# Two heads in one operand for the level products of a triangular inverse

## The edit

The two heads of a partition pair are put side by side in one operand. `y1` is one product for both heads (weights 64x128); its masked result is kept block diagonal over the heads, which needs the off-diagonal blocks zeroed by the mask and larger buffers, cleared at the start; `q0` takes weights of 128x64 and 64 moving columns, `q1` weights of 128x128 and 32 moving columns. There are 8 products of a kind in a level in place of 16, in two groups by `p` rather than by head, and `q1` stands in one block after `q0` rather than half of it between the `y1` products of the next level. The first level takes 8 products with 128 moving columns in place of 16 with 64. The work between the levels takes its PSUM from banks 6 and 7. The normalization of the first half moves to the last pair of chunks and partly to the last stage, and one of two groups of attention products moves there too; the loads of three gate chunks move behind the last level, and those of `ga` behind the normalization.

```diff
-        lev.append(((il // b) % 2 == 1) & (t // b == il // b - 1))
+        col = t % 32 // b * 2 * b + t % b
+        lev.append(((il // b) % 2 == 1) & (col // b == il // b - 1) & (t // 32 == i // RL))
...
+    def by_heads(ap, p):
+        return ap[:, P * p:P * p + P]
+    def stacked(ap, p, par):
+        return ap[:, P * p + 64 * par:P * p + 64 * par + 64]
+    def both_heads(l, p, par):
+        at = P * (2 * par + p % 2)
+        return y1s[l][p // 2][:, at:at + P]
...
-    groups = [(p, par) for p in range(RP) for par in range(2)]
+    groups = [[(p, par) for p in (2 * q, 2 * q + 1) for par in range(2)] for q in range(2)]
...
             # first_level
-                for p, par in groups:
-                    for hh in range(2):
-                        o = tile64(par ^ hh)
-                        last = nc.tensor.matmul(m.ps[tile64(par), rows_bank(n, hh), cell(p)], hx(x0, p, hh)[o], eye[o],
-                                                start=True, stop=True)
+                for p, par in groups[0] + groups[1]:
+                    at = P * (p % 2)
+                    last = nc.tensor.matmul(m.ps[tile64(par), FIRST_BANK + p // 2, at:at + P], stacked(x0, p, par),
+                                            m.const("ident"), start=True, stop=True)
...
-            def y1_product(i, l, hh, p, par):
+            def y1_product(i, l, p, par):
                 r = tile64(par)
-                return nc.tensor.matmul(m.ps[tile64(par ^ hh), rows_bank(i, hh), half_cell(p)],
-                                        mats_s[i % 3][r, par, hh, p, 64:128], blocks(hx(inv[i % 2], p, hh)[r], l, 0),
-                                        start=True, stop=True)
+                bank, cols = y1_place(p, par)
+                both = mats_s[i % 3][r, par, 1, p, :, :].rearrange("p h c -> p (h c)")
+                return nc.tensor.matmul(m.ps[:, bank, cols], both, blocks(by_heads(inv[i % 2], p)[r], l, 0), start=True, stop=True)
...
+            def q0_product(i, l, p, par):
+                bank, cols = q0_place(p)
+                return nc.tensor.matmul(m.ps[tile64(par), bank, cols], stacked(invt[i % 2], p, par),
+                                        blocks(both_heads(l, p, par), l, 0), start=True, stop=True)
+            def q1_product(i, l, p, par):
+                bank, cols = q1_place(l, p, par)
+                return nc.tensor.matmul(m.ps[:, bank, cols], both_heads(l, p, par),
+                                        blocks(stacked(invt[i % 2], p, par), l, 1), start=True, stop=True)
             def rows_of_level(i, l):
+                for q in range(2):
+                    if l == 1:
+                        pe.wait_ge(first_rows, 2 * i + q + 1)
+                        if i:
+                            pe.wait_ge(cols_grown, cols_count(i - 1, LAST, q))
+                    else:
+                        pe.wait_ge(rows_grown, rows_count(i, l - 1, q))
+                        if q:
+                            pe.wait_ge(cols_grown, cols_count(i, l - 1))
+                    for p, par in groups[q]:
+                        last = y1_product(i, l, p, par)
+                    last.then_inc(y1, 1)
             def growth_of_level(i, l):
                 ...
+                else:
+                    pe.wait_ge(cols_grown, cols_count(i, l - 1))
+                for q in range(2):
+                    pe.wait_ge(y1_masked, n + q + 1)
+                    for p, par in groups[q]:
+                        last = q0_product(i, l, p, par) if l < LAST else q1_product(i, l, p, par)
+                    last.then_inc(q0 if l < LAST else q1, 1)
+                if l < LAST:
+                    for p, par in groups[0] + groups[1]:
+                        last = q1_product(i, l, p, par)
+                    last.then_inc(q1, 1)
...
             # VectorE: the mask reads 256 columns in place of 128, the two adds of q1 become one of 256
+            def mask_level(i, l, q):
+                lv = compact(m.const("levels")[:, l * RL:(l + 1) * RL], l).unsqueeze(1).to_broadcast([P, RP, RL >> l, 1 << l])
                 ...
+                nc.vector.tensor_tensor(blocks(y1s[l][q], l, 0).rearrange("r (a n) s -> r a n s", a=RP),
+                                        y1_cells(q).rearrange("r a (n s) -> r a n s", s=1 << l), lv, ALU.mult).then_inc(y1_masked, 1)
...
             # last stage
-            for j in (2, 3):
+            for j in (1, 2, 3):
                 attention_product(pe, j)
...
+            for n in range(3):
+                gn.scale(dve, n)
+            gn.invert(dve, 3)
+            gn.scale(dve, 3)
```

More of the change, by code:

```diff
@@ L3112, in rwkv_scan @@
     gn = m.norm
-    mats_s = [w[:, 2048 * b + 2048:2048 * b + 4096].rearrange("p (d h a x) -> p d h a x", d=2, h=2, a=RP) for b in range(3)]
+    mats_s = [w[:, 2048 * b + 2048:2048 * b + 4096].rearrange("p (d x a h c) -> p d x a h c", d=2, h=2, x=2, a=RP) for b in range(3)]
     inv, invt = [t[:, 0:512], t[:, 1536:2048]], [t[:, 512:1024], t[:, 2048:2560]]
@@ L3117, in rwkv_scan @@
     x0 = t[:, 2816:3328]
-    y1s = [None, m.xtra[:, 0:512], m.xtra[:, 512:1024], m.xtra[:, 1024:1536], t[:, 1024:1536], t[:, 3328:3840]]
+    y1s_halves = [m.xtra[:, 0:512], m.xtra[:, 512:1024], m.xtra[:, 1024:1536], t[:, 1024:1536], t[:, 3328:3840],
+                  m.chunk(GB_AT[0], half(0)), m.chunk(GB_AT[0], half(1)), m.chunk(GB_AT[1], half(0)), m.chunk(GB_AT[1], half(1)),
+                  m.chunk(GB_AT[2], half(0))]
+    y1s = [None] + [y1s_halves[2 * l:2 * l + 2] for l in range(LEVELS - 1)]
     st = t[:, 2560:2816].rearrange("p (a v) -> p a v", a=RP)
@@ L3121, in rwkv_scan @@
     LAST = LEVELS - 1
-    COLS_BANK, U_BANK = 7, 4
+    U_BANK, FIRST_BANK = 4, 6
     eye = m.const("eye2")
@@ L3165, in products_bank @@
     def products_bank(n, par):
-        return 2 * (n % 2) if n else 2 + 2 * par
+        return FIRST_BANK if n or par == 0 else 2
     def keys_bank(n):
-        return 2 * (n % 2) if n else 6
+        return FIRST_BANK if n else 0
     def blocks(ap, l, q):
@@ L3177, in compact, with y1_place, y1_cells, q0_place @@
         return ap.rearrange("r (n s) -> r n s", s=1 << l)
[L3179 to L3194, removed]
+    def y1_place(p, par):
+        return 2 * (p // 2) + par, slice(256 * (p % 2), 256 * (p % 2) + 64)
+    def y1_cells(q):
+        return m.ps[:, 2 * q:2 * q + 2, :].rearrange("r d (g x) -> r (d g) x", g=2)[:, :, 0:64]
+    def q0_place(p):
+        return 2 * (p // 2), slice(64 * (p % 2), 64 * (p % 2) + 64)
+    def q1_place(l, p, par):
+        at = 32 * (2 * (p % 2) + par)
+        return (2 * (p // 2), slice(at, at + 32)) if l == LAST else (3, slice(P * (p // 2) + at, P * (p // 2) + at + 32))
+    def rows_count(i, l, q):
+        return 2 * ((LAST - 1) * i + l - 1) + q + 1
+    def cols_count(i, l, q=0):
+        return (LAST + 1) * i + l + q
     def chunk_cols(c):
         return slice(RL * c, RL * c + RL)
-    groups = [(p, par) for p in range(RP) for par in range(2)]
+    groups = [[(p, par) for p in (2 * q, 2 * q + 1) for par in range(2)] for q in range(2)]
     z_loaded = [S(f"attn_z_loaded{k}") for k in range(4)]
-    gb_loaded, attn_gated, attn_hi, attn_lo = S("gb_loaded"), S("attn_gated"), S("attn_hi"), S("attn_lo")
+    m.gb_loaded = gb_loaded = S("gb_loaded")
+    attn_gated, attn_hi, attn_lo = S("attn_gated"), S("attn_hi"), S("attn_lo")
     with nc.Block() as block:
@@ L3209, in _ @@
                 load_projected(sp, m, 13 + 4 + k, Z_AT + k, z_loaded[k])
-            for k in range(4):
-                sp.wait_ge(mats_masked, 4 * k + 2)
-                load_projected(sp, m, 21 + KT + k, GB_AT[k], gb_loaded)
+            load_projected(sp, m, 21 + KT + 3, GB_AT[3], gb_loaded)
             sp.wait_ge(attn_gated, 4)
@@ L3218, in _ @@
                     m.finish.load(sp, k - 6, finish_weights(m, k - 6))
+            sp.wait_ge(cols_grown, cols_count(NPAIR - 1, LAST, 1))
+            for k in range(3):
+                load_projected(sp, m, 21 + KT + k, GB_AT[k], gb_loaded)
             sp.wait_ge(y_ready, 2 * NPAIR - 2)
@@ L3243, in turn_values @@
                 for p in range(RP):
-                    last = nc.tensor.matmul(m.ps[:, rows_bank(n, 0), p * P:(p + 1) * P], m.chunk(RV + p, slice(n * P, (n + 1) * P)),
+                    last = nc.tensor.matmul(m.ps[:, FIRST_BANK, p * P:(p + 1) * P], m.chunk(RV + p, slice(n * P, (n + 1) * P)),
                                             m.const("centre"), start=True, stop=True)
@@ L3279, in q1_product @@
[L3279 to L3283, removed]
-            def rows_of_level(i, l):
[L3286 to L3304, removed]
@@ L3306, in growth_of_level @@
             def growth_of_level(i, l):
                 n = 2 * (LAST * i + l - 1)
-                pe.wait_ge(y1_masked, n + 1)
                 if l == 1:
                     pe.wait_ge(invt_ready, i + 1)
[L3311 to L3330, removed]
+                else:
+                    pe.wait_ge(cols_grown, cols_count(i, l - 1))
```

(147 more changed lines are left out.)

42 lines of the change are left out of this document (5 added, 37 removed).

## The computation

```python
def rwkv7_scan(r, w, k, v, a_vec, b_vec):
    def step(state, inp):
        r_t, w_t, k_t, v_t, a_t, b_t = inp
        sa = jnp.einsum('bhvk,bhk->bhv', state, a_t)
        state = (state * w_t[:, :, None, :] + sa[..., None] * b_t[:, :, None, :]
                 + v_t[..., None] * k_t[:, :, None, :])
        y_t = jnp.einsum('bhvk,bhk->bhv', state, r_t)
        return state, y_t
    ...
# then, per head: (y - mean) * rsqrt(var + GN_EPS) * lnx_g + lnx_b, the bonus, a gate, and w_pa;
# the attention branch goes through w_pb, both are merged and go through w_o.
```

## Where the time went without the edit

| | us |
|---|---|
| median of 3 runs | 2399.3 (2388.58 to 2405.24) |
| profiled execution, its own time | 2392.46 |
| its span in the trace | 2390.4 |
| TensorE matmul busy in the span | 2336.9 (98%) |
| TensorE weight load busy | 1886.0 (79%) |
| VectorE busy | 1633.0 (68%) |
| ScalarE busy | 1011.6 (42%) |
| GpSimd busy | 741.2 (31%) |

### Its profile

How to read it: one execution, slowest core, us unless ns; L and a number is a source line. 1 busy time by engine, 2 the same in 40 slices (tenths; PEclk the granted TensorE clock), 3 DMA queues, 4 the chain that set the end, 5 groups by cost and what they waited for, 6 DMA issues and landing times. The chain is left out here.

```text
span 2390.4 us, 40016 instructions
## 1 busy us (share of the span) xinstructions
PE 2336.9 (98%) x15904; PEld 1886.0 (79%) x15904; DVE 1633.0 (68%) x2642; ACT 1011.6 (42%) x1704; POOL 741.2 (31%) x400
## 2 busy tenths in 40 slices
PE   9999999999999999999999899999999998999998
PEld 6888888887888888888877558787787667987787
DVE  5113652289789787898685499999997764556742
ACT  5205553364344343455543365445433663223332
POOL 2222424410000000005573216456362302231874
PEclk9999999999999999999999999999999999999999
DMA  4112312154642735403234204242244302012523
GB/s 153 45 46 100 130 45 108 52 220 176 264 172 76 286 115 214 178 36 106 71 116 161 69 20 135 73 132 95 94 145 104 79 19 66 28 48 75 209 80 115
DMA packets 116280, 266.15 MB, mean 111 GB/s; under 512 B 34648, under 2 KB 48384, under 8 KB 108928
## 3 DMA queue, kind: packets, MB, share of 16 engines
q1 hardware_dynamic: 109184, 251.01, 30.8%
q10 hardware_dynamic: 6912, 12.59, 1.5%
HBM read 214.59 MB, written 50.02 MB: 111 GB/s over the span
## 5 line engine op out<-in xcount | busy, mean ns | idle before, releaser
L336 PE MATMUL ps<-region_rounded,weights_hi_by_slot 128*128 128x512 f32 x1264 | 501.4, 397 | 2.4 <-DVE region_rounded L2323 2.1
L338 PE MATMUL ps<-region_rounded,weights_lo_in_place 128*128 128x512 f32 x1264 | 492.4, 390 | 0.0
L337 PE MATMUL ps<-region_rounded,weights_hi_by_slot 128*128 128x512 f32 x1264 | 491.9, 389 | 0.0
L330 POOL TENSOR_TENSOR weights_lo_in_place<-wbuf,weights_hi_by_slot 128x1024 fp32r<-128x1024 f32 x127 | 313.9, 2474 | 453.8 <-ACT weights_hi_by_slot L323 424.9
L336 PEld LDWEIGHTS ps<-region_rounded,weights_hi_by_slot 128*128 128x128 f32 x1264 | 237.3, 188 | 62.5 <-issue 8.3
L337 PEld LDWEIGHTS ps<-region_rounded,weights_hi_by_slot 128*128 128x128 f32 x1264 | 237.4, 188 | 50.9 <-issue 3.3
L338 PEld LDWEIGHTS ps<-region_rounded,weights_lo_in_place 128*128 128x128 f32 x1264 | 237.3, 188 | 50.0
L323 ACT CAST weights_hi_by_slot<-wbuf 128x1024 fp32r<-128x1024 f32 x129 | 133.9, 1044 | 146.1 <-DMA wbuf<-w_o 47.7
L1935 POOL TENSOR_TENSOR tmp<-tmp 128x512 f32<-128x512 f32 x14 | 21.4, 1530 | 541.2 <-ACT tmp L1742 540.8
L1498 PE MATMUL ps<-region_rounded,weights_hi_by_slot 128*128 128x512 f32 x448 | 175.1, 391 | 2.9 <-DVE mod L2162 2.0
L2792 DVE MAX8 gcols<-region 128x8 f32<-128x384 f32 (+5 forms) x192 | 171.6, 894 | 6.6
(11 more groups left out here) (447 smaller groups left out, 4807.7 us busy)
## 6 DMA issues: line engine op xcount, KB each, us to landing
region_rounded<-scratch_mlp_lo SPq DMA_DIRECT2D x21, 1024.0 KB, 4.9
region_rounded<-scratch_mlp_hi SPq DMA_DIRECT2D x21, 1024.0 KB, 6.9
wbuf<-w_hn SPq DMA_DIRECT2D x37, 512.0 KB, 4.0
wbuf<-w_mlp SPq DMA_DIRECT2D x32, 512.0 KB, 5.8
region<-w_mlp SPq DMA_DIRECT2D x32, 512.0 KB, 6.9
region<-xT SPq DMA_DIRECT2D x24, 512.0 KB, 5.7
wbuf<-w_in SPq DMA_DIRECT2D x24, 512.0 KB, 3.5
xtra<-w_ada SPq DMA_DIRECT2D x48, 256.0 KB, 3.0
```

What stands on the lines that cost most here:

```text
L330: self.nc.gpsimd.tensor_tensor(self.m.lo4[:, n % SLOTS, :], self.m.raw4[:, n % SLOTS, :], self.hi_tile(n).bitcast(F32), ALU.subtract).then ...
L336: nc.tensor.matmul(out, m.hi4[:, s, w], m.rounded(hi + k, half(hf)), start=(k == 0), stop=False)
L337: nc.tensor.matmul(out, m.hi4[:, s, w], m.rounded(lo + k, half(hf)), start=False, stop=False)
L338: return nc.tensor.matmul(out, m.lo4[:, s, w], m.rounded(hi + k, half(hf)), start=False, stop=(k == KT - 1))
```

## Measured

The edit cost 5.3% of the run time.

The changed kernel took 2525.8 us (median of 4 runs, 2513.24 to 2535.82) against 2398.4 us for the kernel before: 1.0532 of its time, 95% interval 1.0471 to 1.0593, 127 us more. The direction was forecast, the size was not: 2441 us was predicted, with 2462 us as the upper bound.

What follows compares the result with a forecast made beforehand. TensorE was taken to bound the second scan: four levels at 3.05 us and one at 2.6 us, 5 us more a pair, plus 0.4 us for the first level; eight pairs, about +43 us. Forecast 2441 us, 8 in 10 between 2412 and 2462.

Steps and rivals of the forecast that it cites:

- The step that failed: Second scan: how fast TensorE gets through loads and products counts; record times came from the kernel before, 18 ns each.
- TensorE bounds the scan, and the count of products does not matter: Second scan: TensorE's groups follow nearly without a gap, VectorE fits beneath; speed of loads and products counts, not their number.
- The distance of small products is set by the width of the weights in a tile, not by the columns moved: Scan levels: a full 128x128 load takes about 0.1 us a record, with one or 128 moving columns.
- The sum, +43 us for the array: Second scan: levels take 14.8 us a pair, 5 us more, first level adds 0.4 us; eight pairs about +43 us.
- The 0.4 us a pair for the first level: First level of each pair: streaming 128 columns in place of 64 adds 0.4 us.
- Up to 1 us a pair of short waits hidden by longer groups: Second scan: longer groups hide some short waits of before, a gain of up to 1 us a pair.
- The rival, that wide loads hide behind a product of 32 columns and the time stays at about 2390 us: Scan: full-array record takes 56 ns, pairs lose waits, about 2390 us; no own chance, within 1% had 0.14.
- 0 to 5 us for the normalization moved to the last stage: Last stage: normalization moved there from VectorE in the scan may cost 0 to 5 us.

## Review

### Why the direction was right and the size three times too small

The changed kernel took 127 us more. The main cause, 85 us of it, is TensorE's clock: with 32 columns moved for each 128x128 load the scan ran at a mean of 0.70 of full clock. The version that moves 64 columns in place of 32, with the same loads, kept a clock of 1.00 and took 2441.1 us in place of 2525.8 us. The other 43 us are the array: there are half as many products, but two of the three kinds have weights of 128 columns where 64 stood before, and the distance of loads grows with these columns (alone, 0.112 us a record with 128x128 weights, 0.029 us with 64x64 on the diagonal). At full clock that made 2441.1 us against 2398.4 us before.

- **The step that failed: the sum has no term for the clock.** The prediction said that what counts is how fast TensorE gets through its loads, took that speed from rows of the kernel before at full clock, and carried it over without a reason. The changed scan alternates between 1.0 and 0.5 (2.4 and 1.2 GHz), and in half-clock stretches 16 full loads took 3.49 us in place of 1.86 us and a pair 49.9 us in place of 30.0 us. That was the largest term, 84.7 us, and it was not in the sum at all. The kernel before already showed that the clock is not fixed: it was 0.83 from 2020 to 2040 us of the same scan, a row that does not stand in the prediction. But that fall came after TensorE had stood still for 2.66 of 8.00 us; that the clock would fall in a busy engine could not be read from it.
- **TensorE bounds the scan, and the count of products does not matter.** Right. The changed kernel has fewer TensorE instructions (13,984 against 15,904) and is slower, and its matmuls were busy 331.37 of 335.30 us of the scan.
- **The distance of small products is set by the width of the weights in a tile, not by the columns moved.** Right, though the row it was read from for one moving column was one of products, 0.95 us for 8, and not of loads, which took 1.08 us there. Alone, 128x128 loads took 0.112 us a record with 64 and with 128 moving columns, 64x128 on alternating halves 0.056 us, 128x64 and the 64x64 diagonal 0.029 us. The Trainium skill, page "TensorE: Matmul & The Clock Gate", section "LDWEIGHTS (loading the stationary operand)", says that the time of a load goes by its columns and not by its rows. These rows agree: one load of 64 rows by 128 columns took 188 ns in the mean and one of 128 rows by 64 columns 138 ns, and at the same number of values the wider one had twice the distance (0.056 against 0.029 us).
- **The sum, +43 us for the array.** Near, and in part by luck. Its terms were too small: at full clock 0.97, 0.55 and 1.86 us for the three groups of a level, where 0.9, 0.45 and 1.7 us had been taken. From the kernel before to the version at full clock, TensorE's busy time in the scan grew by 56.0 us (187.09 to 243.06 us). Its idle time shrank by 9.1 us (13.0 to 3.9 us). And the median of the kernel before, from which the sum starts, holds some 8 us of lost clock: its runs went from 2389.8 us at a mean clock over the program of 0.999 to 2405.2 us at 0.989. That the version at full clock took 2441.1 us, the very figure forecast, is these three together. Undone one by one, the 128x128 product gives back 40.1 us (2441.1 to 2401.0 us) and the 64x128 product 18.2 us (2441.1 to 2422.8 us). The kernel with both undone and the first level too took 2384.7 us, which is below the kernel before. The 0.4 us a pair for the first level was not shown alone.
- **Up to 1 us a pair of short waits hidden by longer groups.** The size came out: the 9.1 us of idle time less are about 1.1 us for each of the eight pairs. That longer groups did it was not tried apart.
- **What the clock hung on.** Waits were not needed: in the changed scan the engine had hardly any, and TensorE alone, with nothing to wait for, fell to 0.5 in a block of 128x128 products with 32 columns and stood at 1.0 with 64. Two useless products of 192 columns a level made the changed kernel 31 us faster (2494.6 us). The same page of the Trainium skill, section "Why this matters for your kernels", advises against long idle gaps between bursts of matmuls, so that the clock does not drop. By that advice alone this scan would have kept its clock, and the trace does not agree: matmuls busy 10.00 and weight loads 9.48 of 10 us at a clock of 0.50. Which mix of products is enough stays open: with only the 64x128 product undone the clock also came back for most of the scan (2438.5 us).
- **The rival, that wide loads hide behind a product of 32 columns and the time stays at about 2390 us.** Wrong: at full clock the loads stood 0.116 us apart in the scan (1.86 us for 16), where the rival had 56 ns.
- **0 to 5 us for the normalization moved to the last stage.** The last stage took 191.0 us against 190.3 us before: less than 1 us.

### What to carry to other kernels

Before two operands are stacked to halve the number of small f32 products, compare the columns of weights to be loaded per tile, not the number of instructions: here a wider load with zero blocks in it cost its full width (1.86 us for 16 records of 128x128, against 0.9 us for 32 of 64x64 that do the same work). A sum of TensorE durations holds only at the clock at which they were read, so look at the granted clock stretch by stretch, and where a change shifts the mix of loads and moved columns, price the same sum at half the clock as a case of its own, even if the engine has no gaps. Moving more columns under a load that takes longer anyway cost nothing here and brought 85 us.

### What the runs showed of the hardware

- TensorE's clock can fall with no gap in its work: alone, 128x128 loads with 32 moving columns were busy 100.00 of 100 us at a clock of 0.50, and the same loads with 64 columns ran at 1.00.
- Doubling the moving columns of one product, unused results included, made a kernel 84.7 us faster at the same number of loads.
- A block of 64x64 products on four corners ran at 0.014 us a record while the clock was full and at 0.026 us over the block, most of it at a clock of 0.50; the same products on two corners took 0.029 us a record at 1.00. The shape with more products in a time was not the one that kept the clock. The block on four corners had stood still for 1.74 of 4.00 us just before it fell; whether that or the shape mattered was not tried.
- The spread of a kernel's runs followed the clock: 0.7 us over 4 runs where the scan ran at full clock, 22.6 us for the changed kernel, whose mean clock over the program went from 0.956 to 0.966.
